# A two-layer decoder step: plain tile order in two norms, the result in four transfers, and operand splits moved behind a phase

## The edit

It has three parts. In norms 2 and 4 the squares are taken in the order of the tiles, where before the last two were exchanged: now tile 7 is the square that PE reads directly, and Pool adds tile 6. `pe_norm(4)` has one more wait, for all adds but the last. The result leaves in four transfers of two tiles each, each sent when its tiles are scaled, where before one transfer followed the eighth tile. For the input projection of the second layer, PE reads the tiles in plain order (before: pairwise exchanged, `TURNED`). ACT squares and splits tile 2p after the product m % 7 == 4 and tile 2p+1 after m % 7 == 6. DVE writes the low parts of tiles 0 to 3 after m = 16, 19, 22 and 25, and those of tiles 4 to 7 after the last add, where before it wrote two after each row pair.

```diff
-        LATE = (0, 1, 2, 3, 4, 5, 7, 6)
...
         def act_square(n, k):
...
-                act_h_ready(n, LATE[k] if n in (2, 4) else k)
+                act_h_ready(n, k)
...
-            tile = LATE[k] if n in (2, 4) else k
-            nc.scalar.activation(sq[:, k % 2, :], h[:, tile, :], ACT.Square).then_inc(sg("norm_sq"), 1)
+            nc.scalar.activation(sq[:, k % 2, :], h[:, k, :], ACT.Square).then_inc(sg("norm_sq"), 1)
...
         def pe_norm(n):
...
+            if n == 4:
+                nc.tensor.wait_ge(sg("h_new"), 7 * QUADS * 2 * STEPS - 1)
...
-        TURNED = (1, 0, 3, 2, 5, 4, 7, 6)
...
         def pe_odd(u0, n):
...
-                    pe_unit(u0, GROUP, 0, j, X_SPLIT,
-                            lambda k: nc.tensor.wait_ge(sg("x_split"), KT * n + TURNED.index(k) + 1), ks=TURNED, order=TURNED)
+                    pe_unit(u0, GROUP, 0, j, X_SPLIT, x_tiles(n))
...
         def act_ffn(n, u0, more=True):
...
-                    if last and m % 7 == 6:
-                        p = m // 7
-                        for k in (2 * p, 2 * p + 1):
-                            act_square(2 * n + 2, k)
-                            if more:
-                                act_h_hi(2 * n + 2, TURNED[k])
+                    if last and m % 7 in (4, 6):
+                        k = 2 * (m // 7) + (m % 7 == 6)
+                        act_square(2 * n + 2, k)
+                        if more:
+                            act_h_hi(2 * n + 2, k)
...
+        H_LO = (16, 19, 22, 25)
+
         def dve_ffn(n, u0, more=True):
...
-                    if last and more and m % 7 == 6:
-                        dve_h_lo(2 * n + 2, TURNED[m // 7 * 2])
-                        dve_h_lo(2 * n + 2, TURNED[m // 7 * 2 + 1])
+                    if last and more and m in H_LO:
+                        dve_h_lo(2 * n + 2, H_LO.index(m))
+                if last and more:
+                    for k in range(len(H_LO), KT):
+                        dve_h_lo(2 * n + 2, k)
...
-            sp.wait_ge(sg("x_f"), 2 * KT)
-            sp.dma_start(y, xn[:, :, :]).then_inc(sg("y_out"), 16)
-            sp.wait_ge(sg("y_out"), 16)
+            for k in range(0, KT, 2):
+                sp.wait_ge(sg("x_f"), KT + k + 2)
+                sp.dma_start(y[:, k:k + 2, :], xn[:, k:k + 2, :]).then_inc(sg("y_out"), 16)
+            sp.wait_ge(sg("y_out"), 16 * (KT // 2))
```

## What the kernel has to compute

```python
def _rmsnorm(x, g, eps=1e-6):
    xf = x.astype(jnp.float32)
    y = xf * lax.rsqrt(jnp.mean(xf * xf, axis=-1, keepdims=True) + eps)
    return (y * g.astype(jnp.float32)).astype(x.dtype)

def _sq_relu_mlp(x, w_up, w_down):
    return jnp.square(jax.nn.relu(x @ w_up)) @ w_down

for l in range(DEPTH):                       # DEPTH = 2
    # l = 0: attention and gated DeltaNet; l = 1: HGRN2, after its own input projection
    hp = hp + mixer(_rmsnorm(hp, ln_mix[l]))
    hp = hp + _sq_relu_mlp(_rmsnorm(hp, ln_ffn[l]), w_up[l], w_down[l])
y_prompt = _rmsnorm(hp, ln_final)[:, N_META:]
```

## Where the time went without the edit

| what | value |
|---|---|
| median of three runs | 1812.25 us |
| the profiled execution, its own time | 1814.62 us |
| its span in the profile | 1812.8 us |
| PE busy | 1679.8 us (93%) |
| DVE busy | 1171.1 us (65%) |
| ACT busy | 760.7 us (42%) |
| Pool busy | 463.3 us (26%) |
| PE's share of the chain that ended last | 78% |
| DVE's share of that chain | 12% |

### Profiler output for the unedited kernel

One profiled execution on the slowest core, in us unless ns is written; L12 is line 12 of the kernel. 1 busy time (PEld: TensorE's weight loads), 2 busy tenths in 40 slices (PEclk: granted clock), 3 DMA queues, 4 the chain that ended last, 5 costly groups with the idle time before them and its releaser, 6 DMA issues.

```text
span 1812.8 us, 34123 instructions
## 1 busy us (share of the span) xinstructions
PE 1679.8 (93%) x13982; PEld 1572.9 (87%) x13982; DVE 1171.1 (65%) x2000; ACT 760.7 (42%) x1405; POOL 463.3 (26%) x443
## 2 busy tenths in 40 slices
PE   6899977889899999999999999788899999999995
PEld 6888855878799999999999998566689999999995
DVE  6599948673647858595873322466764776858595
ACT  5234524433434434342541224566743434435342
POOL 1145300062022214040430000455502222314052
PEclk9999978888999999999999999876789999999997
DMA  7111220100222222222222222111122232222221
GB/s 211 46 59 59 100 71 1 48 3 1 88 82 82 95 71 92 82 83 93 71 89 82 82 82 70 60 50 50 50 84 81 72 105 74 91 82 82 93 71 54
DMA packets 37371, 133.27 MB, mean 74 GB/s; under 512 B 4832, under 2 KB 7856, under 8 KB 36704
## 3 DMA queue, kind: packets, MB, share of 16 engines
q1 hardware_dynamic: 35552, 122.11, 19.8%
q0 software_dynamic: 1088, 6.25, 1.0%
q10 hardware_dynamic: 576, 2.73, 0.5%
HBM read 119.90 MB, written 10.84 MB: 72 GB/s over the span
## 4 chain that ended last, share of the span: by engine, by line
PE 78%; DVE 12%; issue 4%; ACT 2%; DMA 1%; POOL 1%; SPq 1%; POOLq 0%; DVEq 0%; ACTq 0%
PE ps L463 39%; PE ps L647 18%; PE ps L2072 3%; PE ps L452 3%; PE ps L2528 1%; DVE arena L1634 1%; PE ps L2577 1%; DVE best L1636 1%; PE ps L1217 1%; DMA h<-in_x 1%; PE ps L1240 1%; PE ps L1237 1%; DVE wsp L439 1%; DVE arena L1006 1%; PE ps L372 1%
## 5 line engine op out<-in xcount | busy, mean ns | idle before, releaser
L463 PE MATMUL ps<-x_hi,wsp 128*128 128x296 f32 x3840 | 695.7, 302 | 21.7 <-DVE wsp L439 16.0
L463 PEld LDWEIGHTS ps<-x_hi,wsp 128*128 128x128 f32 x3840 | 577.9, 189 | 30.5 <-DVE wsp L439 21.7
L463 PE MATMUL ps<-x_lo,wsp 128*128 128x296 f32 x1920 | 418.3, 299 | 0.0
L435 ACT ACTIVATE wsp<-ring 128x1024 fp32r<-128x1024 f32 x136 | 144.0, 1060 | 525.3 <-PE ps L463 472.2
L463 PEld LDWEIGHTS ps<-x_lo,wsp 128*128 128x128 f32 x1920 | 314.5, 190 | 0.0
L647 PE MATMUL ps<-hid,wst 128*128 128x296 f32 x1536 | 218.8, 300 | 4.3 <-DVE h L838 3.0
L439 DVE TENSOR_TENSOR wsp<-ring,wsp 128x1024 fp32r<-128x1024 f32 x136 | 172.0, 1265 | 77.6 <-ACT wsp L435 76.7
L647 PEld LDWEIGHTS ps<-hid,wst 128*128 128x128 f32 x1536 | 212.5, 188 | 7.3 <-issue 7.3
L875 POOL TENSOR_TENSOR cst<-ring 128x512 f32<-128x512 f32 x32 | 50.0, 1563 | 560.2 <-issue 516.4
L647 PE MATMUL ps<-hid,wsp 128*128 128x296 f32 x1152 | 163.7, 300 | 2.5 <-issue 2.5
L647 PEld LDWEIGHTS ps<-hid,wsp 128*128 128x128 f32 x1152 | 159.4, 188 | 4.1 <-DVE wsp L721 4.1
(11 more groups left out here) (394 smaller groups left out, 2766.9 us busy)
## 6 DMA issues: line engine op xcount, KB each, us to landing
ring<-in_w SPq DMA_DIRECT2D x200, 512.0 KB, 3.2
arena<-in_shgrn SPq DMA_DIRECT2D x8, 512.0 KB, 3.6
out_hgrn_s<-arena SPq DMA_DIRECT2D x8, 512.0 KB, 2.9
arena<-in_kvpages SPq DMA_DIRECT2D x16, 192.0 KB, 2.5
h<-in_x SPq DMA_DIRECT2D x4, 592.0 KB, 8.3
out_y<-xn SPq DMA_DIRECT2D x1, 2368.0 KB, 7.7
arena<-in_sdelta POOLq DMA_DIRECT2D x1, 2048.0 KB, 8.1
out_delta_s<-arena POOLq DMA_DIRECT2D x1, 2048.0 KB, 7.4
```

The costliest lines, as they stand in the source:

```text
L435: nc.scalar.activation(wsp[:, j % 2, 0, :], ring[:, j % SLOTS, :], ACT.Copy).then_inc(w_hi, 1)
L463: mm = nc.tensor.matmul(ps[:, 2 * (j % 2) + e, 0:HALF], a[:, k * P:(k + 1) * P], b[:, k, e * HALF:(e + 1) * HALF], start=(k == order[0] an ...
```

## On the chip

The kernel now needs 0.67% less time.

After the change six runs took 1802.18 to 1808.59 us, with a median of 1804.55 us. Six runs of the kernel before took 1812.14 to 1822.27 us, with a median of 1818.62 us; the three runs shown above are the faster half of these. The ratio is 0.9933, with a 95% interval of 0.9918 to 0.9948: 12.2 us less on 1818.62 us, with an interval of 9.5 to 14.9 us. The two medians differ by 14.1 us, which also lies in this interval. The spans of the two profiled executions differ by 10.3 us (1812.8 and 1802.5 us).

What follows compares the result with a forecast made beforehand. The prediction took serial chains, not PE's work, to set the time in two places, the kernel's end and the first MLP's last step. 3.4 + 4.4 + 2.5 = 10.3 us saved gave 1802.0 us, range 1799.0 to 1806.0.

Steps and rivals of the forecast that it cites:

- The final norm: Kernel's end: tile 6's addition and the `rn` matmuls run before the last products finish; about 3.4 us removed.
- 2.18 us or less: Kernel's end: time for the matmuls on tile 7's square, the only ones remaining; sums end near 1794 or somewhat before.
- The transfers: Output: three of four transfers overlap the scalings, the last (592 KB) takes an estimated 3.3 us; 4.4 us saved.
- The splits: First MLP's last step: low parts no longer make DVE's adds late for PE; 2.5 of 2.95 us saved.
- The strongest way to the other side: ACT's earlier squares and splits starve DVE and PE, small transfers queue; 20 us more, about 1829 us; chance of slower 0.02.

## Afterwards

### Why the prediction was right in its mechanism and wrong in its sizes

**The main cause.** The change made the kernel 12.2 us faster (ratio 0.9933, interval 0.9918 to 0.9948; the profiled spans differ by 10.3 us). It is the sum of three separate terms, each shown by a run that made that part alone: the final norm's order (ratio 0.9984; 8.12 us become 4.37 us between the last add and the first scaling), the four transfers (0.9976; 14.22 us become 9.98 us from the first scaling to the end), and the operand splits of the second layer, whose low parts no longer delay DVE's adds in the last step of the first MLP (0.9972; 46.12 us become 42.82 us from its fourth product to the projection). Together the three make 0.0068 of the time, the full change 0.0067; each is known to about 0.0012.

**The forecast as a whole.** It was 10.3 us less than 1812.25 us, which is 1802.0 us with a range of 1799.0 to 1806.0 us, and it named these three terms. A ratio of 1802.0/1812.25 = 0.9943 lies inside the measured interval, at its slow end. The median after the change, 1804.55 us, lies in the range, but the runs reach 1808.59 us. Two steps failed. The first is a term of the sum: the splits were put at 2.5 us and measured 3.27 us, most of the 0.9 us by which the three measured terms (3.75 + 4.18 + 3.27 = 11.20 us) exceed the forecast 10.3 us (the 12.2 us of the ratio can't be told from 11.20 us within its interval). The second is the level that the sum was taken from: three runs with a median of 1812.25 us, where the same kernel took a median of 1818.62 us in all six. The two errors oppose each other, a level 6.4 us too low and a gain too small, so that the median after the change lies in the range is partly luck. A range of 7 us is about as wide as the spread of six runs of one kernel (6.4 us after, 10.1 us before).

**The final norm: forecast 3.4 us, measured 3.75 us.** The forecast said that Pool's addition and the `rn` matmuls would move ahead of the last add, and they did. It took the ones-matmuls on tile 7's square at "2.18 us or less", which was their time before; by that number the gain is 2.8 us, and 3.4 us supposes about 1.6 us. They take 1.26 us. Before, PE had stood still for 3.1 us ahead of these matmuls, and the granted clock over them was 0.62 (1.00 is the upper of the two levels, 2.4 GHz, and 0.50 the lower, 1.2 GHz). After the change PE stands still for only 0.59 us and the granted clock is 1.00. The two stretches, before and after (columns: stretch: length, then busy us, with instructions, of PE, PEld, DVE, ACT and Pool, granted clock, DMA share and GB/s; PEld is PE loading weights):

```profile
1793.53:1797.03 3.50, 3.50 (x8) 2.00 (x8) 0.00 (x0) 0.00 (x0) 0.00 (x0) 0.62 0.00 0
```

```profile
1787.89:1790.93 3.04, 2.43 (x10) 1.25 (x8) 0.77 (x1) 0.70 (x1) 0.00 (x0) 1.00 0.00 0
```

How much of the 3.75 us is the clock shows in the run that changed the splits alone. It kept the old norm and the wait of 3.1 us, but there the clock stayed at 1.00 over the ones-matmuls, they took 2.26 us and not 3.50 us, and the stretch from the last add to the first scaling was 6.88 us. Its rows (start us, us, engine, line, operation [idle before <-releaser]):

```profile
1792.28 0.77 DVE L838 TENSOR_TENSOR h<-h,ps 128x592 f32<-128x592 f32 x1 [1.17 <-PE ps L646]
...
1795.35 1.26 PE L372 MATMUL ps<-rn,cst 128*128 128x296 f32 x4 [3.10 <-POOL rn L331]
...
1799.16 6.05 DVE L385 SCALAR_TENSOR_TENSOR xn<-h,vec,rn 128x592 f32<-128x592 f32 x8 [6.11 <-ACT rn L362]
```

So the order itself is worth 6.88 - 4.37 = 2.5 us, and 1.2 us more came from the clock in the execution that was profiled before. The run with the four transfers alone, with the same old norm, had the lower clock too (granted 0.59) and a stretch of 8.37 us. The forecast took its prices from a stretch with the lowered clock and did not name the clock; that 3.4 us came near 3.75 us owes something to that.

**The transfers: forecast 4.4 us, measured 4.18 us.** The last transfer was estimated at 3.3 us and takes 3.4 us; the three ahead of it are hidden by the scalings, as forecast. With 7.7 us for 2368 KB and 3.4 us for 592 KB, a line through the two gives 2.4 us for each 1000 KB and 2.0 us that no size removes. It is an estimate from two points: the 512 KB outputs, which landed in 2.9 us, lie below the 3.2 us that it gives for them. The Trainium skill, page "DMA: Bandwidth & Descriptors", section "Anatomy of one DMA — SWDGE (gpsimd) path", puts the fixed part at about 2.0 us for transfers issued by GpSimd; these transfers, issued by SyncE, agree with it by that estimate. The fixed part of the first three transfers is hidden behind the scalings and the last transfer, and only the last one's is exposed.

**The splits: forecast 2.5 us, measured 3.27 us.** This is the term that was mis-sized. The forecast counted the waits that PE's rows list, 2.95 us, and took off a little for ACT's new order. The listed waits for adds fell from 3.0 to 0.7 us, which is 2.3 us; but the same 302 matmuls also became 1.00 us shorter at a granted clock of 1.00 in both stretches, which the forecast put at nothing: short waits between matmuls stand inside PE's busy rows. The mechanism was right. In the kernel before, DVE's adds were late because a pair of low parts took 3.55 us in one go. With the low parts alone put back there in the new kernel, PE waits 4.4 us for adds and the stretch is 48.27 us, 5.4 us longer than after the change, of which 1.7 us are longer matmuls at a lowered clock.

What the forecast did not see is that the pair's 3.55 us was no fixed price. A low part took up to 1.87 us where tensor operations of Pool ran beside it. In the new places, with none beside them, all eight took 0.82 to 0.83 us; the four in a row after the step's last add took 3.07 us. So writing two next to each other is not by itself what made them slow. How the gain divides between the pairs taken apart, the four low parts after the last add and the distance to Pool's operations stays open, since the run put all three back at once.

**The strongest way to the other side** was that ACT's squares and splits, now ahead of two weight blocks, would starve DVE and PE, and that the four transfers would queue up. The second did not happen. The first is real but small: with the pairs of low parts put back, ACT's order left the stretch 2.15 us longer than in the kernel before, 0.7 us of it in longer matmuls. After the change DVE still waits three times 0.99 us for a weight block of ACT's. PE does not wait behind the first two. Behind the third, DVE works without a pause up to the add for which PE waits its last 0.70 us, so that wait may be ACT's in part:

```profile
930.57 0.85 DVE L718 TENSOR_TENSOR wst<-ring,wst 128x512 fp32r<-128x512 f32 x1 [0.99 <-ACT wst L710]
```

Whether the old order of ACT with the new places of the low parts would be faster still was not tried.

### What to carry to other kernels

Read the time behind the last matmul as a chain of its own: take the piece that is ready first through the slow engine and leave the last piece for the short way, and send the result in parts while it is still being made, so that only the last part's fixed cost is exposed. Where another engine waits for an engine's results, move that engine's extra work to where its reader comes late, and look in the timeline at what runs beside it: the same low part took 0.83 us in its new place and up to 1.87 us beside Pool's operations, and the old places of the low parts cost the new kernel 5.4 us in its profile. Sum the busy time of the waiting engine over the stretch as well as its listed waits, since short waits hide in busy rows. Time the kernel before more often before a level is forecast; a ratio is known far better than the level of a few runs.

### What the runs showed that was not expected

The projection behind the splits gave some of the gain back in the execution that was profiled. The first fence is the chain of waits before, the second after (start us, us, what): the same 1104 matmuls take 1.23 us more.

```profile
949.79 151.00 PE ps L463 x1104
```

```profile
948.85 152.23 PE ps L462 x1104
```

The granted clock over the first 5 us of these matmuls was 1.00 before and 0.67 after, between the two levels (columns as for the stretches above; before, then after):

```profile
949.79:954.90 5.11, 5.11 (x39) 5.11 (x39) 1.91 (x2) 1.82 (x6) 0.00 (x0) 1.00 0.08 19
```

```profile
948.85:954.00 5.15, 5.15 (x28) 5.15 (x28) 1.91 (x2) 1.82 (x6) 0.00 (x0) 0.67 0.10 19
```

Just before, PE ran eight ones-matmuls and 20 matmuls of a single column for the norm, without standing still. The change is not what brings the drop: it also came in the runs with the final norm alone and with the four transfers alone (152.23 and 152.53 us for the 1104 matmuls), which keep the old splits (the second is the kernel before, unchanged, up to this point), and in the run with the splits alone (152.23 us), and it stayed away with the low parts put back in pairs (151.00 us). What decides it from one execution to the next stays open.

The other surprise is how much unchanged work differs between executions. From the projection's start to the last add of the kernel, a stretch that none of the three terms covers, the six profiled executions took 849.8 to 856.2 us; this scatter is larger than any of the three terms, which is why they were read from the stretches around the change as well as from the totals.
